# The first feed-forward product in pairs of column groups, its last K stretch by seven block products

## What was changed

The first product no longer runs in eight groups of a half, but in four pairs of groups, each over four octets; the last octet of each pair is done by seven block products, with token sums of the last K stretch made once. Its results are added up from the seven banks and the plain ones into `us`, two groups at a time, and ReLU and square are both done by ScalarE. The second product keeps three octets of seven products, now the third, sixth and eighth. The order of the seven products is b11, t1, b21, b22, t2, t3, t4. The loops are written out as one list of pieces. The place of `x1` is used for `us` and `u_sums` during the first product, so x is written to the output and read back once in each half.

In the diff, `q` counts pairs of both halves (six in each: `pr` 0 to 3 of the first product, 4 and 5 of the second), `o` is the octet in a pair, and `l` the piece in a pair. VectorE and ScalarE go through the pieces in order: at piece p first `between(p)`, then the split of piece p + 4.

```diff
-OCTETS = 8
-PRODUCTS = ("b11", "b21", "b22", "t1", "t2", "t3", "t4")
-SEVENS = (0, 3, 5)
-OCTET_PIECES = [len(PRODUCTS) if o in SEVENS else 4 for o in range(OCTETS)]
-HALF_PIECES = 2 * sum(OCTET_PIECES)
-MORE_PIECES = HALF_PIECES - 64
-SUMS = 8
+PRODUCTS = ("b11", "t1", "b21", "b22", "t2", "t3", "t4")
+SEVENS_1, SEVENS_2 = (3,), (2, 5, 7)
...
-        x1 = sb("x1", [P, TT, D], F32, 144)
+        x1 = sb("x1", [P, TT, D], F32, 145)
...
-        us = sb("us", [P, TT, N], F32, 202)
+        x7_lo = sb("x7_lo", [P, 4, 2, P], F32R, 141)
+        x7_hi = sb("x7_hi", [P, 4, 2, P], F32R, 218)
+        us = sb("us", [P, 2, TT, N], F32, 145)
...
+        def place(X):
+
+            half, x = divmod(X, HALF_OCTETS)
+            pr, o = divmod(x, 4) if x < 16 else (4 + (x - 16) // 8, x % 8)
+            return half, pr, o
+
+        def is_seven(X):
+            _, pr, o = place(X)
+            return o in (SEVENS_2 if pr >= 4 else SEVENS_1)
+
+        sizes = [7 if is_seven(X) else 4 for X in range(2 * HALF_OCTETS)]
+        starts = [8 * QF0 + sum(sizes[:X]) for X in range(2 * HALF_OCTETS)]
+        sevens = [sum(is_seven(x) for x in range(X)) for X in range(2 * HALF_OCTETS)]
+        pieces = [(X, n) for X in range(2 * HALF_OCTETS) for n in range(sizes[X])]
...
+            def eight(X):
+
+                half, pr, o = place(X)
+                q = 6 * half + pr
+                if q == 0 and o:
+                    pe.wait_ge(ev["e_lo"], 4 * o + 4)
+                if pr == 4:
+                    pe.wait_ge(ev["u_lo"], 8 * half + o + 1)
+                wh, wl, c0 = (st_hi, st_lo, 4 * o) if pr < 4 else (u_hi[o], u_lo[o], 0)
+                ends = octet(q, 2 if pr < 4 else 6) == X
+                for j, banks in enumerate(((p2, p4), (p3, c22))):
+                    for t in range(TT):
+                        if o == 0 and q == 0:
+                            if t == 0:
+                                pe.wait_ge(acc_free, 2 * GF0 + 1 + j)
+                            else:
+                                pe.wait_ge(ev["e_lo"], 12)
+                        elif o == 0 and j == 0:
+                            pe.wait_ge(ev["c_read"], 4 * q if t else 4 * q - 3)
+                        for m in range(2):
+                            if t == 0:
+                                pe.wait_ge(lo_ready, starts[X] + 2 * j + m + 1)
+                            slot = (starts[X] + 2 * j + m) % PIECES
+                            for kk in range(2):
+                                for a, (w, v) in enumerate(((wh, hi), (wl, hi), (wh, lo))):
+                                    last = pe.matmul(banks[t], w[:, c0 + 2 * m + kk, P * t:P * t + P], v[:, slot, kk, :],
+                                                     start=o == 0 and m == 0 and kk == 0 and a == 0,
+                                                     stop=ends and j == 1 and t == 1 and m == 1 and kk == 1 and a == 2)
+                            if t == 1:
+                                last.then_inc(piece_used, 1)
+                    if q == 0 and o == 0 and j == 0:
+                        x_turn(3)()
+                    if 1 <= pr <= 4 and o == 0 and j == 1:
+                        u_turn(half, 2 * pr - 2)
+                    if 1 <= pr <= 4 and o == 1 and j == 0:
+                        u_turn(half, 2 * pr - 1)
...
+            def seven(X):
+
+                half, pr, o = place(X)
+                q = 6 * half + pr
+                begins = o == (SEVENS_1 if pr < 4 else SEVENS_2)[0]
+                if q == 0:
+                    pe.wait_ge(ev["e_lo"], 16)
+                    pe.wait_ge(ev["s_lo"], 1)
+                elif pr in (0, 5):
+                    if begins:
+                        pe.wait_ge(ev["c_copied"], q)
+                        pe.wait_ge(ev["c_more"], more0(q - 1) + 3)
+                        pe.wait_ge(ev["c_sum"], 2 * q)
+                elif begins:
+                    pe.wait_ge(ev["u_lo"], 8 * half + 2 * pr)
+                if pr == 4:
+                    pe.wait_ge(ev["s_lo"], 3 * half + SEVENS_2.index(o) + 2)
+                banks = {"b11": p1, "b21": p2, "b22": p3, "t1": p5, "t2": p6, "t4": p4, "t3": p7}
+                parts = {"b11": 0, "b21": 1, "t4": 2, "t1": 3, "t2": 4, "t3": 5, "b22": 6}
+                for n, name in enumerate(PRODUCTS):
+                    pe.wait_ge(lo_ready, starts[X] + n + 1)
+                    slot = (starts[X] + n) % PIECES
+                    c = parts[name]
+                    if pr >= 4:
+                        wh, wl = u_hi[o][:, c], u_lo[o][:, c]
+                    elif c >= 3:
+                        wh, wl = x7_hi[:, c - 3], x7_lo[:, c - 3]
                     else:
+                        k0, t = ((12, 0), (14, 0), (14, 1))[c]
+                        wh, wl = (w[:, k0:k0 + 2, P * t:P * t + P] for w in (st_hi, st_lo))
                     alone = name in ("b11", "t1", "t2", "t3")
                     for kk in range(2):
                         for a, (w, v) in enumerate(((wh, hi), (wl, hi), (wh, lo))):
                             last = pe.matmul(banks[name], w[:, kk, :], v[:, slot, kk, :],
...
+            def u_relu(q, t):
+
+                act.wait_ge(ev["c_read"], 4 * q + (4 if t else 2))
+                act.wait_ge(ev["c_more"], more0(q) + 1 + t)
+                n = 8 * (q // 6) + 2 * (q % 6) + t
+                act.activation(us[:, :, t, :], us[:, :, t, :], ACT.Relu, scale=rstd2[:, t:t + 1])\
+                    .then_inc(ev["u_relu"], 1)
+                act.wait_ge(ev["u_relu"], n + 1)
+                act.activation(us[:, :, t, :], us[:, :, t, :], ACT.Square).then_inc(ev["u_squared"], 1)
...
+                n = 3 * half + SEVENS_2.index(g) + 1
+                act.wait_ge(ev["x_kept"], 16 * half + 16)
+                act.wait_ge(ev["s_made"], 4 * n)
+                act.activation(u_copy[:], src, ACT.Copy).then_inc(ev["uc_made"], 1)
+                act.activation(u_hi[g][:, 0:2], src[:, :, 0:P].rearrange("p (c k) t -> p c k t", c=2), ACT.Copy)
+                act.activation(u_hi[g][:, 2], src[:, 2:4, P:2 * P], ACT.Copy).then_inc(ev["u_hi"], 1)
...
+                act.activation(hi[:, a % PIECES], src, ACT.Copy).then_inc(hi_ready, 1)
+
+            def copy_p1(q):
+                if q and q % 6 in (0, 5):
+                    act.wait_ge(ev["c_more"], more0(q - 1) + 4)
+                elif q:
+                    act.wait_ge(ev["c_read"], 4 * q - 2)
+                act.wait_ge(ev["c_sum"], 2 * q)
+                act.wait_ge(piece_used, product_done(last_seven(q), "b11"))
                 act.activation(sum2[:], p1, ACT.Copy).then_inc(ev["c_copied"], 1)
...
+            def keep_x(half):
+
+                if half:
+                    act.wait_ge(ev["c_read"], 24)
+                    act.wait_ge(ev["c_more"], more0(6))
+                act.dma_start(out_v, x1[:]).then_inc(ev["x_kept"], 16)
+
+            def x_again(half):
+
+                act.wait_ge(ev["s_made"], 4 * (3 * half + 4))
+                act.wait_ge(ev["s_lo"], 3 * half + 4)
+                act.wait_ge(ev["u_turned"], 8 * half + 8)
+                act.wait_ge(ev["x_kept"], 16 * half + 16)
+                act.dma_start(x1[:], out_v).then_inc(ev["x_returned"], 16)
+
...
+                if 1 <= pr <= 4:
+                    if l < 2:
+                        u_relu(q - 1, l)
+                    if l == 5:
+                        u_hi_step(half, 2 * pr - 2)
+                    if l == 7:
+                        u_hi_step(half, 2 * pr - 1)
+                    if l == 8 and 2 * pr - 2 in SEVENS_2:
+                        s_hi_step(half, 2 * pr - 2)
+                    if l == 10 and 2 * pr - 1 in SEVENS_2:
+                        s_hi_step(half, 2 * pr - 1)
+                if pr == 4 and l == 14:
+                    x_again(half)
+                if q == 11 and l == 6:
+                    store(slice(0, TT), slice(0, 2 * N), 44, more0(11))
...
+            def sum_two(q):
+                dve.wait_ge(ev["c_copied"], q + 1)
+                dve.wait_ge(piece_used, product_done(last_seven(q), "t2"))
+                add(sum2[:], p6, sum2[:], ev["c_sum"])
+
+            def sum_three(q):
+                dve.wait_ge(ev["c_sum"], 2 * q + 1)
+                dve.wait_ge(piece_used, product_done(last_seven(q), "t3"))
+                add(sum3[:], p7, sum2[:], ev["c_sum"])
+
+            def us_c11(q):
+                half, pr = divmod(q, 6)
+                dve.wait_ge(ev["u_turned"], 8 * half + 2 * pr)
+                dve.wait_ge(ev["x_kept"], 16 * half + 16)
+                dve.wait_ge(ev["c_copied"], q + 1)
+                dve.wait_ge(piece_used, product_done(last_seven(q), "b21"))
+                add(us[:, 0, 0], p2, sum2[:], ev["c_read"])
+
+            def us_c12(q):
+                dve.wait_ge(ev["c_sum"], 2 * q + 1)
+                add(us[:, 1, 0], p3, sum2[:], ev["c_read"])
+
+            def us_c22(q):
+                dve.wait_ge(ev["c_sum"], 2 * q + 2)
```

(302 more changed lines are left out.)

296 lines of the change are left out of this document (114 added, 182 removed).

## What the kernel has to compute

```python
D_MODEL, SEQ, D_FF = 2048, 256, 8192

def reference(x, ..., ln2_w, w_ff1, w_ff2):
    ...
    x = x + jnp.einsum("bsd,de->bse", mixed, w_out[l])
    h = _rmsnorm(x, ln2_w[l])
    u = jax.nn.relu(jnp.einsum("bsd,df->bsf", h, w_ff1[l]))
    x = x + jnp.einsum("bsf,fd->bsd", jnp.square(u), w_ff2[l])
    return x
```

## Where the time went without the edit

| | before |
|---|---|
| median of 3 runs | 1527.35 us (1527.03 to 1528.93) |
| profiled execution, its own time | 1528.7 us |
| profiled execution, span | 1526.9 us |
| TensorE (PE) busy | 1518.2 us, 99% |
| weight loads (PEld) busy | 1263.2 us, 83% |
| VectorE (DVE) busy | 1045.9 us, 68% |
| ScalarE (ACT) busy | 788.6 us, 52% |
| DMA, mean over the span | 181 GB/s |
| granted TensorE clock | 1.0 in the profiled execution |

### One profiled run, no edit

The page is one execution under the profiler, slowest core; times in us unless marked ns, Lnnn a source line. Parts: engine busy times, 40 slices in busy tenths (PEclk is TensorE's granted clock), DMA queues, the critical chain, the costliest instruction groups (busy, mean ns, idle before and its releaser), DMA issues.

```text
span 1526.9 us, 18779 instructions
## 1 busy us (share of the span) xinstructions
PE 1518.2 (99%) x7132; PEld 1263.2 (83%) x7132; DVE 1045.9 (68%) x1238; ACT 788.6 (52%) x885; POOL 74.4 (5%) x121
## 2 busy tenths in 40 slices
PE   9999999999999999999999999999999999999999
PEld 7888888888888888888888888888888888888887
DVE  5867635777776877776655555578877555578976
ACT  5554445666654544554444645555554545555543
POOL 5000000000040100100000000000000000000000
PEclk9999999999999999999999999999999999999999
DMA  8455554444554444445655656556556555556662
GB/s 285 167 201 186 193 193 142 162 165 138 166 166 156 146 140 143 144 153 171 243 192 171 192 189 193 182 192 204 197 198 211 183 182 188 191 191 198 217 208 96
DMA packets 140291, 276.08 MB, mean 181 GB/s; under 512 B 7104, under 2 KB 7616, under 8 KB 139968
## 3 DMA queue, kind: packets, MB, share of 16 engines
q1 hardware_dynamic: 138960, 273.05, 54.3%
q10 hardware_dynamic: 1264, 2.13, 0.4%
HBM read 273.06 MB, written 2.10 MB: 180 GB/s over the span
## 4 chain that ended last, share of the span: by engine, by line
PE 95%; DVE 3%; issue 1%; ACT 1%; DMA 0%; SPq 0%; DVEq 0%; ACTq 0%
PE acc L491 65%; PE wk L911 7%; PE acc L911 7%; PE wk L887 5%; PE wk L507 2%; PE acc L887 2%; DVE lo L1369 1%; PE wk L755 1%; PE wk L630 1%; DVE diag L1388 1%; PE wk L603 1%; PE wk L746 1%; PE wk L590 0%; DVE both__109 L1388 0%; ACT hi L940 0%
## 5 line engine op out<-in xcount | busy, mean ns | idle before, releaser
L1369 DVE TENSOR_TENSOR lo<-raw,hi 128x1024 fp32r<-128x1024 f32 x384 | 469.6, 1228 | 348.4 <-ACT hi L940 339.4
L940 ACT ACTIVATE hi<-raw 128x1024 fp32r<-128x1024 f32 x383 | 404.9, 1058 | 429.8 <-PE acc L491 422.8
L491 PE MATMUL acc<-hi,st_hi 128*128 128x512 f32 x1312 | 524.4, 400 | 2.2 <-DVE gates L1685 1.6
L491 PE MATMUL acc<-lo,st_hi 128*128 128x512 f32 x1312 | 511.7, 390 | 0.0
L491 PE MATMUL acc<-hi,st_lo 128*128 128x512 f32 x1312 | 511.0, 389 | 0.0
L491 PEld LDWEIGHTS acc<-hi,st_hi 128*128 128x128 f32 x1312 | 246.7, 188 | 51.9 <-issue 3.3
L491 PEld LDWEIGHTS acc<-lo,st_hi 128*128 128x128 f32 x1312 | 246.2, 188 | 52.2
L491 PEld LDWEIGHTS acc<-hi,st_lo 128*128 128x128 f32 x1312 | 246.8, 188 | 48.1 <-issue 1.0
L1317 ACT ACTIVATE hi<-raw 128x1024 fp32r<-128x1024 f32 x116 | 122.9, 1061 | 136.0 <-PE wk L911 116.4
L1934 DVE TENSOR_TENSOR lo<-raw,hi 128x1024 fp32r<-128x1024 f32 x116 | 141.1, 1222 | 53.0 <-ACT hi L1317 50.5
L911 PE MATMUL acc<-hi,u_hi 128*128 128x512 f32 x160 | 62.2, 389 | 0.0
(11 more groups left out here) (296 smaller groups left out, 1709.0 us busy)
## 6 DMA issues: line engine op xcount, KB each, us to landing
raw<-in_w_ff SPq DMA_DIRECT2D x128, 1024.0 KB, 5.2
raw<-in_w_in SPq DMA_DIRECT2D x99, 1024.0 KB, 4.9
raw<-in_w_out SPq DMA_DIRECT2D x16, 1024.0 KB, 5.1
raw<-in_w_gdn_proj SPq DMA_DIRECT2D x8, 1024.0 KB, 5.0
raw<-in_w_swa_proj SPq DMA_DIRECT2D x4, 1024.0 KB, 5.1
x_tok<-in_x SPq DMA_DIRECT2D x2, 1024.0 KB, 9.5
x<-in_x SPq DMA_DIRECT2D x1, 2048.0 KB, 7.6
raw<-in_w_in SPq DMA_DIRECT2D x2, 512.0 KB, 8.0
```

Source lines behind the costliest of these rows:

```text
L491: last = pe.matmul(acc[:, t], w[:, k0 + 2 * m + kk, P * t:P * t + P], v[:, (i + more) % PIECES, kk, :], start=m == 0 and kk == 0 and a == ...
L940: act.activation(hi[:, (i + more) % PIECES], raw[:, i // 2 % RAW, 2 * (i % 2):2 * (i % 2) + 2, :], ACT.Copy)\
L1369: dve.tensor_tensor(lo[:, (i + more) % PIECES], raw[:, i // 2 % RAW, 2 * (i % 2):2 * (i % 2) + 2, :], hi[:, (i + more) % PIECES].bitcast(F ...
```

## Expected

The prediction took TensorE to bound the feed-forward part and summed 1527.35 - 10.9 + 42 + 11 + 4 to about 1573 us, slower. It predicted 1572 us, range 1554 to 1585.

## On the chip

Slower: a run takes 3.6% more time than it did.

The changed kernel takes 1583.63 us (median of 4 runs, 1578.09 to 1587.58); the kernel before took 1528.14 us in the same comparison. The ratio is 1.0363, with a 95% interval of 1.0347 to 1.0379: 55 us slower.

A forecast was written before the change was run, and what follows sets the result against it.

The forecast's parts named there:

- The saving: First product: 6 matmuls fewer in each of eight pairs, 48 in all, taking 10.9 us off.
- The waits at the ends of pairs: At eleven pair boundaries TensorE waits for VectorE's four bank reads: about 3.8 us lost at each, 42 us.
- The wait for the last hidden group: Third octet of each half's fourth pair index waits for the eighth group's `u_lo`: about 5.5 us, twice, 11 us.
- The end: After the last product VectorE still has some 4 us more of sums than before.
- The spill: Spilling x runs beside the weights, with the queues 60% busy, and costs nothing.

## Looking back

### Why the prediction was right in its direction, and where its sum was off

The prediction was 1572 us, between 1554 and 1585; the kernel took 1583.6 us where the kernel before took 1528.1. The main cause of the slowdown is the order of VectorE's work at the ends of the pairs: TensorE stops there eleven times for 2.9 to 3.1 us, because VectorE reads the last bank that the next pair overwrites (`p4`, for the result block c21) only behind splits of pieces that are not needed yet. Three of the eleven stops are at ends of pairs of the second product, where no matmul was saved: with the third octet of seven products moved from the sixth place to the last, its bank reads now stand there too. With only the reads of that bank put ahead of two splits the kernel took 1552.1 us, 30.8 of its 55.5 us of excess less. The second cause is one late split of the last hidden group; with that one moved forward alone the kernel took 1571.7 us, and with both 1540.2 us.

Point by point:

- **The saving.** The prediction took 48 matmuls at 0.226 us, 10.9 us, off the time. The count fell by just 48, and the pace at full clock stayed at 0.227 us. The saving is there by count and pace, and the waits are larger.
- **The waits at the ends of pairs.** The prediction had the mechanism, eight splits and six bank reads in VectorE's queue against 9.5 us of products and 2.7 us of cover, but it put 3.8 us for each, 42 us in all. The trace has 33 us, 2.93 to 3.13 us each: at the end of the first pair the read was done 15.1 us after the last octet had begun, and not 16. The prediction took each split at its recorded 1.22 us; where VectorE works without a gap, the operation behind a split starts 1.13 us after it, and eight splits are 0.7 us shorter by that.
- **The wait for the last hidden group.** The prediction said 5.5 us, twice, in the first pair of the second product; the trace has 5.24 us, twice.
- **The end.** The prediction said that VectorE has some 4 us more of sums after the last product; it ends 4.6 us after TensorE, where in the kernel before it was 0.7 us: 3.9 us more.
- **The term that was missing.** The prediction let TensorE go on at full pace after a wait. In the trace, the granted clock was half for 30.7 us in all behind eight of the thirteen long waits, which costs at most 15.4 us, half of that time. With both orders mended (the reads ahead of the two splits and the last hidden group earlier), no such stretch is left in this part of the work. This term is what took the time to the upper edge of the range; that it stayed inside is in part luck, as the 9 us too many at the ends of pairs made up for part of it.
- **The spill.** The prediction said that writing x out and reading it back costs nothing. Without the spill the kernel took 1581.7 us, within the 1578 to 1588 us that it took with it, so at most a few us are due to it. But a weight tile that came late beside the write held TensorE for 2.1 us at the start of the first product, and without the spill it did not.

The sum as the profiled executions show it: 33 us at the ends of pairs (eleven waits, each counted from where the next matmul should have started), 10.5 for the last hidden group, 2.1 at the start, 1.3 in three shorter waits, at most 15.4 of half clock, 3.9 at the end, less 10.9 for the matmuls: 55 us at most. The span grew by 52.2 us; but at the 3525th matmul, ahead of the feed-forward part and the same in both, the changed kernel was 3.4 us earlier (721.4 us for 724.8), and from there to the end it took 55.6 us longer.

With both orders mended the kernel is still 12.8 us over the kernel before: 16 us of waits, none over 1.4 us from where the next matmul should have started, and 3.9 us at the end remain, against 10.9 saved; some 4 us are not explained. That the 10.9 us would show in full if these went too was not tried.

### What to carry to other kernels

When work is taken from the engine that sets the time, look at what has to happen between its last use of a bank and the next one: here 10.9 us of matmuls saved came with eleven stops of 3 us, because the reads that free the banks stood in program order behind work that was not urgent. An engine that is busy three quarters of the time can still be late by its order alone; putting two splits behind one read at each end of a pair gave back more than half of the loss. Count a wait of about 3 us on TensorE as more than its length, since the matmuls behind it may run at half clock, as they did behind six of eleven here.

### What the runs showed of the hardware

- TensorE's granted clock fell to half behind some waits and not others. Before each of the waits of 2.9 us and more it had made matmuls at 1.0 for at least 16 us with no wait over 0.3 us. Of the eleven waits of 2.9 to 3.1 us six had a stretch of half clock behind them in the changed kernel, and seven each with the last hidden group moved and without the spill; both waits of 5.2 us had one in the changed kernel, with the bank reads moved and without the spill. From 840 us on there was none behind waits under 1.5 us. The stretches began from 3.0 us before to 1.5 us after the first matmul behind the wait, and were 3.4 or 6.8 us long.
- In such a stretch matmuls of 512 columns start 0.427 us apart, otherwise 0.227 us. The Trainium skill (TensorE: Matmul & The Clock Gate, Part 1: The HAM clock gate) says that the clock knows only these two levels, 1.2 and 2.4 GHz. The trace agrees: every stretch is at 0.5 or 1.0. The same part gives 426.7 ns and 215.7 ns from start to start for 512 columns at the two levels; the first agrees, and at full clock this kernel, with a weight load for each matmul, shows 227 ns, which decides here.
- VectorE's operations overlap at their ends: a split of 128 x 1024 is recorded with 1.22 us, but an operation behind it that does not read its result starts 1.13 us after it. A sum of 128 x 512 is recorded with 0.69 us; the operation behind it starts after 0.61 us, or after 0.72 us where it reads the result of that sum.
